# Where the residual's rows are squared for the RMS norm: GpSimd or ScalarE

## The edit

ScalarE computes the squares of `x` into the two `sqt` slots, with one activation per row placed among its casts, and the loop of casts of rounds 0 and 2 is unrolled for it. GpSimd keeps the copy of the first square and the 14 adds of each round. The sums of TensorE and the semaphores' counts stay as they were.

```diff
@@ block.gpsimd
-            def residual_squares(Y0, round_, after):
-
+            def residual_squares(round_, after):
 
                 pool.wait_ge(*after)
                 t0, a0 = KT * round_, SQ_ADDS * round_
-
-                def square_of(m, s):
-                    pool.wait_ge(y_free, 2 + Y0 + m + 1)
-                    xm = row(x, m)
-                    pool.tensor_tensor(sqt[:, s, :], xm, xm, ALU.mult).then_inc(sqt_done, 1)
-
-                def add(m, s):
-                    pool.wait_ge(sqt_done, t0 + m + 1)
-                    pool.wait_ge(sq_done, a0 + m)
-                    pool.tensor_tensor(sq[:, 0:SEQ], sq[:, 0:SEQ], sqt[:, s, :], ALU.add).then_inc(sq_done, 1)
-
-                square_of(0, 0)
                 pool.wait_ge(sqt_done, t0 + 1)
                 pool.tensor_copy(sq[:, 0:SEQ], sqt[:, 0, :]).then_inc(sq_done, 1)
                 for m in range(1, KT - 1):
-                    if m > 1:
-                        pool.wait_ge(sq_done, a0 + m - 1)
-                    square_of(m, m % 2)
-                    add(m, m % 2)
-                square_of(KT - 1, 1)
+                    pool.wait_ge(sqt_done, t0 + m + 1)
+                    pool.wait_ge(sq_done, a0 + m)
+                    pool.tensor_tensor(sq[:, 0:SEQ], sq[:, 0:SEQ], sqt[:, m % 2, :], ALU.add).then_inc(sq_done, 1)
@@ block.scalar
-            def square(c0):
+            def residual_square(Y0, round_, after, m):
+
+                if m == 0:
+                    act.wait_ge(*after)
+                elif m > 1:
+                    act.wait_ge(sq_done, SQ_ADDS * round_ + m - 1)
+                act.wait_ge(y_free, 2 + Y0 + m + 1)
+                act.activation(sqt[:, m % 2, :], row(x, m), ACT.Square).then_inc(sqt_done, 1)
+
+            def square(c0, Y0, round_, after):
                 load_sqrt()
-                with act.Fori(0, KT // 2) as i:
-                    for e in range(4):
-                        split(c0 + 4 * i + 4 + e, c0 + e)
+                for m in range(KT):
+                    split(c0 + 2 * m + 4, c0 + 2 * m)
+                    if m:
+                        residual_square(Y0, round_, after, m - 1)
+                    split(c0 + 2 * m + 5, c0 + 2 * m + 1)
+                residual_square(Y0, round_, after, KT - 1)
@@ def ffn
                 load_sqrt()
                 c3 = c2 + 4 * PARTS[1]
+                m = 0
                 for c in range(c3 + 4, c3 + 28):
                     if c < N_CHUNKS:
                         split(c, c)
-
-            square(C_WO)
+                    if 2 * (c - c3 - 4) >= 3 * (m + 1):
+                        residual_square(Y0 + KT, 2 * layer + 1, (norm_summed, after), m)
+                        m += 1
+                for m in range(m, KT):
+                    residual_square(Y0 + KT, 2 * layer + 1, (norm_summed, after), m)
```

More of the change, by code:

```diff
@@ L464, in residual_squares @@
                 for m in range(1, KT - 1):
-                    if m > 1:
-                        pool.wait_ge(sq_done, a0 + m - 1)
-                    square_of(m, m % 2)
-                    add(m, m % 2)
-                square_of(KT - 1, 1)
[L471 to L474, removed]
+                    pool.wait_ge(sqt_done, t0 + m + 1)
+                    pool.wait_ge(sq_done, a0 + m)
+                    pool.tensor_tensor(sq[:, 0:SEQ], sq[:, 0:SEQ], sqt[:, m % 2, :], ALU.add).then_inc(sq_done, 1)
+            residual_squares(0, (o_taken, 1 + HEADS))
+            residual_squares(1, (norm_summed, NRM_L0F + 1))
+            residual_squares(2, (norm_summed, NRM_L1 + 1))
+            residual_squares(3, (norm_summed, NRM_L1F + 1))
         @block.scalar
@@ L707, in normed, with ffn @@
                         between(m)
-            def ffn(c0, T0, P0, layer):
+            def ffn(c0, T0, P0, Y0, layer, after):
                 def pair(c, T, Pn, f, j, s):
@@ L744, in ffn @@
                         split(c, c)
-            square(C_WO)
+                    if 2 * (c - c3 - 4) >= 3 * (m + 1):
[3 more added lines that the diff above has]
+                    residual_square(Y0 + KT, 2 * layer + 1, (norm_summed, after), m)
+            square(C_WO, Y_WO, 0, (o_taken, 1 + HEADS))
             normed(4, H_L0F, SH2)
-            ffn(C_FFN0, T_UP0, 0, 0)
+            ffn(C_FFN0, T_UP0, 0, Y_FFN0, 0, NRM_L0F + 1)
             def spectrum(g):
@@ L772, in _ @@
                 fourier(g)
-            square(C_FNO)
+            square(C_FNO, Y_FNO, 2, (norm_summed, NRM_L1 + 1))
             normed(6, H_L1F, 6 + SH2)
-            ffn(C_FFN1, T_UP1, FT, 1)
+            ffn(C_FFN1, T_UP1, FT, Y_FFN1, 1, NRM_L1F + 1)
             std(7, SEQ)
```

## The program it belongs to

```python
def _rmsnorm(x, g):
    xf = x.astype(jnp.float32)
    y = xf * lax.rsqrt(jnp.mean(xf * xf, axis=-1, keepdims=True) + NORM_EPS)
    return (y * g.astype(jnp.float32)).astype(x.dtype)

# each layer i (mixer: attention in layer 0, Fourier in layer 1)
x = x + g1 * yx
x = x + g2 * _conv_ffn(_modulate(_rmsnorm(x, norm2_g[i]), sh2, sc2), ...)
...
return _rmsnorm(x, final_norm_g)
```

## Where the time went without the edit

| | before |
|---|---|
| median of 3 runs | 2293.54 us (2290.47 to 2293.94) |
| the profiled execution's own time | 2292.81 us |
| its span | 2291.0 us |
| PE busy | 2211.6 us (97%) |
| DVE busy | 1714.6 us (75%) |
| ACT busy | 1151.1 us (50%) |
| POOL busy | 177.1 us (8%) |
| chain that ended last, by engine | PE 92%; DVE 5%; issue 1%; ACT 1% |

### Profiler output for the unedited kernel

One profiled execution on the slowest core, in us unless ns is written; L12 is line 12 of the kernel. 1 busy time (PEld: TensorE's weight loads), 2 busy tenths in 40 slices (PEclk: granted clock), 3 DMA queues, 4 the chain that ended last, 5 costly groups with the idle time before them and its releaser, 6 DMA issues.

```text
span 2291.0 us, 46076 instructions
## 1 busy us (share of the span) xinstructions
PE 2211.6 (97%) x17426; PEld 2131.6 (93%) x17426; DVE 1714.6 (75%) x1955; ACT 1151.1 (50%) x1527; POOL 177.1 (8%) x128
## 2 busy tenths in 40 slices
PE   7898999898999999999999999989999999999997
PEld 3577999898999999999999999989999999999997
DVE  6856887788888888788778776988876664445665
ACT  6774554433566666433345443346666663334542
POOL 0000000045000000000000231710000000000013
PEclk9999999998899999999999999979999999999999
DMA  9853565678577777699967753957765555555553
GB/s 351 305 199 119 212 222 209 216 265 322 201 276 280 276 277 276 243 370 376 357 231 281 271 188 110 360 203 270 278 230 190 182 184 167 190 185 187 186 180 126
DMA packets 127799, 547.01 MB, mean 239 GB/s; under 512 B 14576, under 2 KB 15088, under 8 KB 107248
## 3 DMA queue, kind: packets, MB, share of 16 engines
q1 hardware_dynamic: 127728, 546.03, 67.4%
HBM read 543.88 MB, written 2.10 MB: 238 GB/s over the span
## 4 chain that ended last, share of the span: by engine, by line
PE 92%; DVE 5%; issue 1%; ACT 1%; DMA 0%; POOL 0%; DVEq 0%; ACTq 0%; SPq 0%; POOLq 0%
PE bank L1279 26%; PE bank L1280 26%; PE bank L1281 26%; PE bank L1310 2%; PE bank L1285 2%; PE bank L1287 2%; PE bank L1286 2%; PE bank L1344 1%; DVE w_lo L839 1%; PE bank L1502 1%; PE bank L1330 1%; PE bank L1360 1%; PE bank L1362 1%; PE bank L1361 1%; DVE w_lo L784 1%
## 5 line engine op out<-in xcount | busy, mean ns | idle before, releaser
L484 ACT CAST w_hi<-raw 128x1024 fp32r<-128x1024 f32 x624 | 652.0, 1049 | 574.3 <-PE bank L1281 501.8
L784 DVE TENSOR_TENSOR w_lo<-raw,w_hi 128x1024 fp32r<-128x1024 f32 x624 | 772.2, 1249 | 191.1 <-ACT w_hi L484 190.7
L1279 PE MATMUL bank<-h_hi,w_hi 128*128 128x256 f32 x3152 | 893.6, 284 | 12.2 <-DVE w_lo L784 7.8
L1280 PE MATMUL bank<-h_lo,w_hi 128*128 128x256 f32 x3152 | 891.8, 283 | 0.0
L1281 PE MATMUL bank<-h_hi,w_lo 128*128 128x256 f32 x3152 | 891.7, 283 | 0.0
L1279 PEld LDWEIGHTS bank<-h_hi,w_hi 128*128 128x128 f32 x3152 | 601.2, 191 | 12.9 <-issue 12.9
L1280 PEld LDWEIGHTS bank<-h_lo,w_hi 128*128 128x128 f32 x3152 | 600.9, 191 | 0.3 <-issue 0.2
L1281 PEld LDWEIGHTS bank<-h_hi,w_lo 128*128 128x128 f32 x3152 | 600.5, 191 | 0.0
L1279 PE MATMUL bank<-a_hi,w_hi 128*128 128x256 f32 x1408 | 395.8, 281 | 1.8 <-DVE a_lo L788 1.7
L1280 PE MATMUL bank<-a_lo,w_hi 128*128 128x256 f32 x1408 | 395.3, 281 | 0.0
L1281 PE MATMUL bank<-a_hi,w_lo 128*128 128x256 f32 x1408 | 395.2, 281 | 0.0
(11 more groups left out here) (199 smaller groups left out, 2462.7 us busy)
## 6 DMA issues: line engine op xcount, KB each, us to landing
raw<-weights SPq DMA_DIRECT2D x626, 512.0 KB, 4.6
ada<-ada_late SPq DMA_DIRECT2D x160, 1024.0 KB, 4.9
early<-weights SPq DMA_DIRECT2D x72, 512.0 KB, 5.2
kv_raw<-kv_weights SPq DMA_DIRECT2D x8, 512.0 KB, 7.1
ctx_s<-ctxT SPq DMA_DIRECT2D x4, 512.0 KB, 7.2
x<-xT SPq DMA_DIRECT2D x4, 512.0 KB, 10.2
outT<-h_pre SPq DMA_DIRECT2D x4, 512.0 KB, 2.6
dft_s<-dft SPq DMA_DIRECT2D x1, 768.0 KB, 5.8
```

The costliest lines, as they stand in the source:

```text
L484: act.copy(w_hi[:, slot, :], raw[:, slot, :]).then_inc(hi_done, 1)
L784: dve.tensor_tensor(w_lo[:, slot, :], raw[:, slot, :], w_hi[:, slot, :].bitcast(f32), ALU.subtract)\
L1279: pe.matmul(out, wh, hi_part, start=first, stop=False)
L1280: pe.matmul(out, wh, lo_part, start=False, stop=False)
```

## A guess before measuring

TensorE was taken to bound the kernel: 4.6 us gained in rounds 0 and 2, 1.9 us lost in round 1, 0.2 us gained in round 3, together -2.9 us, so 2290.6 us, range 2286.8 to 2294.2.

## Measured

New time over old: 0.9971, so close to no change.

The changed kernel takes 2283.99 us (median of 20 runs, 2278.23 to 2292.57) beside 2291.03 us for the kernel before (20 runs, 2283.96 to 2300.82). The ratio is 0.9971, 95% interval 0.9957 to 0.9985: 6.6 us faster, between 3.4 and 9.9 us. The ratio and its interval come from all the runs, so they need not equal the quotient of the two medians. The profiled execution took 2286.16 us, with a span of 2284.3 us.

A forecast was written before the change was run, and what follows sets the result against it.

The forecast's parts named there:

- TensorE bounds the kernel and the ends of the rounds count: Whole kernel: TensorE is busy for 97% of the span, so what counts is its wait for squares ending each round.
- the last square gives 1.1 us per round: End of rounds 0 and 2: the last square takes ScalarE about 0.42 us, GpSimd 1.52 us; 1.1 us off the path.
- VectorE's lag shrinks by 0.6 us per round: Rounds 0 and 2: GpSimd's operations slow VectorE's; with half of GpSimd's work gone, about 0.6 us less lag.
- The forecast's other way: Rounds 0 to 2: lag and low clock stay, 1.1 us per round back, round 1 costs 4 us; 2295.1 us; slower: 0.05.
- a shorter gap gives 0.6 us of clock per round: End of rounds 0 and 2: after a shorter gap the sum takes 0.70 us instead of 1.22 us; 0.6 us gained.
- round 1, the first FFN, loses 1.9 us: End of round 1: square 14 waits behind the last cast, GpSimd's last add behind it; sum 1.4 to 2.3 us later.
- round 3, the second FFN, gains 0.2 us: End of round 3: no casts left, and the last square took GpSimd 0.61 us; 0.2 us gained.

## Review

### Why the change gained 6.6 us where 2.9 us were forecast

The main cause of the measured outcome is that GpSimd's squares no longer slow VectorE in rounds 0 and 2, the output projection and the Fourier layer's linear map. At the end of these two rounds TensorE's last sum of squares now starts 1.63 and 1.70 us after the last product instead of 4.83 and 5.93 us. Of these 7.4 us, the faster last square gives 2.2 us. The larger part, about 5 us, is VectorE's lag, the time from the last product to the start of its last residual row, which the squares of the rows before the last had built up. With all squares but the last on ScalarE the lag fell from 2.70 to 0.59 us; with a second, useless set of squares on GpSimd it was back at 2.72 us, and no difference in time from the kernel before was left that the runs could show (a ratio of 0.9979 to 1.0009).

The forecast of 2290.6 us was counted from a median of 3 runs, 2293.54 us. The 20 runs put the kernel before at 2291.03 us, so of the 6.6 us between the forecast and the measured 2283.99 us some 2.5 us lie in the starting point; the rest is a change that was sized too small.

**That TensorE bounds the kernel and the ends of the rounds count: right.** The products of rounds 0 and 2 take 93.3 and 89.9 us with and without the change.

**That the last square gives 1.1 us per round: right.** It took GpSimd 1.52 us and takes ScalarE 0.42 us. With this square alone moved, the last sum started 1.08 and 1.07 us earlier.

**That VectorE's lag shrinks by 0.6 us per round: this is the step that failed.** It shrank by 2.10 us in round 0 (2.70 to 0.60) and by 3.14 us in round 2 (3.80 to 0.66). The prediction named a subtract of 1.76 us beside GpSimd's add as the place where VectorE is slowed, and took 0.6 us for half of GpSimd's work. The add stays on GpSimd and that subtract still takes 1.77 us. What the square had lengthened was VectorE's `acc` step, an accumulation over 128x2048 that it does once per row, 2.70 us against 2.35 us; and what counts is not one row's saving but whether a row of VectorE fits into TensorE's. In round 0 it took 5.83 us against 5.68 us, so VectorE lost some 0.15 us on every row. Over the 14 steps from the second row to the last that is 2.1 us, an estimate from these two paces, and the lag shrank by 2.10 us; in round 2, with 5.83 against 5.60 us, it is 3.2 us, and 3.14 us were measured. With 0.35 us off, the row fits, and what is left of the lag, 0.60 us, does not grow with the rows. All of this stood in the profile before: VectorE was busy for every microsecond of 490 to 557. The forecast's other way, that the adds alone keep the lag and the time ends at 2295.1 us, did not come about: with the adds still on GpSimd the lag went.

The Trainium skill, page "SBUF — State Buffer", section "Who interferes with whom", says that a VectorE instruction with two SBUF inputs contends with a GpSimd instruction that reads SBUF, that the ports they share are an exclusive lock, and that ScalarE never waits. The trace agrees: GpSimd's square takes 0.61 us with VectorE idle and 1.46 us beside a subtract, ending 0.54 us after the acc step's recorded start; ScalarE's 64 squares take 0.40 to 0.42 us each.

**That a shorter gap gives 0.6 us of clock per round: too small, by 1.3 us in round 0 and 0.5 us in round 2.** The last sum took 0.70 us instead of 1.22 us, as forecast. But the accumulator sum behind it, also on the path, went from 6.82 to 5.44 us (round 2: 6.83 to 6.19 us). Before, TensorE had idled 1.75 and then 2.38 us ahead of it in round 0, and the granted clock was 0.50 during the whole accumulator sum, the lower of its two levels, 1.2 and 2.4 GHz. After, with 1.20 us idle, it was 0.64 (round 2: 0.50 and 0.56), a mix of the two. This part does not recur from one execution to the next: with the same code for round 2, in a run that differed in the order of rounds 1 and 3 alone, that sum took 3.67 us at a clock of 0.97. Behind the next stage's first product a better clock is worth nothing: from there TensorE runs into a wait for `w_lo`, a part of the weights that VectorE writes, that ended 19.30 us later before and 19.31 us later after, its length 4.95 and 5.78 us.

**That round 1, the first FFN, loses 1.9 us: right in mechanism, nearly in size.** GpSimd's last add waited for the square of the row before the last, which stood behind ScalarE's last cast; the first sum started 2.1 us later and the whole gap grew by 2.6 us. With that square put ahead of the cast the gap was 6.83 us, as before the change, and the kernel took 0.9961 of the time before (0.9949 to 0.9973). A wait of 0.55 us for a residual row inside round 1 came on top, which the prediction did not have.

**That round 3, the second FFN, gains 0.2 us: right.** It gained 0.18 us.

Summed, the forecast had 4.6 us for rounds 0 and 2, and the profiles show 10.4 us of shorter gaps, against 2.6 us lost in round 1. Their difference, 7.8 us, lies within the 3.4 to 9.9 us of the timed runs; which part of it is the clock's steady gain and which its luck in one execution is not settled. That the gaps' 7.8 us and the runs' 6.6 us lie so near each other is partly luck: in the same two profiles the first long FFN stretch was 7.46 us longer and the second 5.81 us shorter.

### What to carry to other kernels

When two engines keep nearly the same pace, compare their periods per row before sizing a saving: a helper that overruns by 0.15 us of 5.83 us had 2.1 us of extra lag after 14 rows here, and taking a third engine's work out of its way removed all of that at once. The sign was a helper without any idle time beside a TensorE at 100%, even though TensorE showed no wait until the end: VectorE was busy for 67.00 of 67 us before, and for 65.64 of 67 us in the like stretch after. When work is moved to an engine that also makes casts, put what the end of a stage waits for ahead of the cast that the end of the stage releases; that was worth 2.4 us of waiting here.

### What the runs showed of the hardware

A wait for the other engine does not show as idle time but inside the instruction's own duration, on both sides. The same add of 128x256 took GpSimd 2.67 us when it was issued just behind the start of the acc step, which took VectorE the next 2 us, and 0.89 us when it was issued near that step's end; 0.73 us is what it took with VectorE idle. Which VectorE instruction is lengthened depends on what GpSimd had issued ahead of it: in round 1 of the changed kernel, where no square is on GpSimd, an add issued 0.79 us ahead of an acc step went with 2.83 us for that step. The page's mean hides this, 1.87 us before and 1.14 us after for an unchanged instruction.

The time of one execution goes largely with the granted clock. Of the 20 runs of the changed kernel the fastest, 2278.23 us, had a mean clock of 0.976, and the slowest two, 2292.43 and 2292.57 us, had 0.968 and 0.969; it is no exact rule, as one of 2292.02 us had 0.971. That spread of 14 us is twice the effect under study, which the repeated runs were needed to show.
